# One kernel for a hybrid attention layer on eight cores: a new order in the sparse heads, the fold copies and the first loads

### What does this kernel compute?

```python
h = rmsnorm(x, norm_g)                        # x: 1024 tokens x 2048
proj = h @ w_in                               # one projection, split into the parts of two head groups
(sb_q, sb_k, sb_v, sb_gate, dq, dk, dv, dsa_gate, iq, ik, iw) = parts
o_sb = stick_breaking_attention(sb_q, sb_k, sb_v)                    # 8 heads x 128
o_sb = head_rmsnorm(o_sb) * silu(sb_gate)
q_d, k_d, v_d = partial_rope(dq), partial_rope(dk), dv               # 8 query heads, 2 key heads
q_i, k_i, w_i = partial_rope(iq), partial_rope(ik), iw * 16 ** -0.5  # 16 heads x 64
o_dsa = dsa_sparse_attention(q_d, k_d, v_d, q_i, k_i, w_i)           # top 256 keys of each query
#   scores = q k * scale, softmax over the chosen keys, times v
o_dsa = head_rmsnorm(o_dsa) * silu(dsa_gate)
x = x + concatenate([o_sb, o_dsa]) @ w_out
return rmsnorm(x, final_g)
```

### Which lines change?

It has five parts.

- Start: the weights of the two sparse key heads for the first four chunks are laid out chunk by chunk, loaded in three pieces (`load_pair`) between the token loads, and split one chunk at a time (four steps of 128x256 instead of two of 128x512). The first half of the tokens of chunk 0 is split before the indexer's weights, and TensorE takes all three sums of that half before the other half. The small constants are loaded only after four sums of squares.
- Folds: from the second fold on, ScalarE and VectorE copy its first part out of PSUM one step later in their lists (`COPY_FOLDS`).
- Sparse heads, buffers: eight raw buffers for the output weights, where there were four, and two PSUM places for a head's output (`o_ps`), where there was one. The transposed stick-breaking heads go into the places of the transposed weights (`tr`).
- Sparse heads, who does what: of each transposed weights or values, VectorE copies the first half and ScalarE the second; VectorE did both.
- Sparse heads, order: high parts of the transposed heads (`split_sb`, `split_m`) stand ahead of the exp (`softmax`) in ScalarE's list, lowest scores of head 2 stand ahead of the mix of head 0 in VectorE's, and the splits of the output weights come two units later.

Besides, the pieces of an unused option (low parts on GpSimd) go, and two semaphores are one. The diff, cut to its core:

```diff
@@ -242,6 +245,10 @@
 
 
 ITEMS = split_items()
+OPENING = [("p", 0), ("pair", 0), ("x", 0)]
+assert ITEMS[:len(OPENING)] == OPENING and JOINT_KV == KV_HEADS + 1
+FIRST_PAIR = WU.index(("pair", 0, 0))
+PAIR_LOADS = 3
 
...
@@ -351,7 +351,7 @@
 COPY_FOLDS = {}
 for e_ in range(FOLDS):
     at_ = END["fold", e_]
-    COPY_FOLDS.setdefault(at_ - 2 + (SPLIT if e_ == 0 else 2), []).append(FOLD_PARTS * e_)
+    COPY_FOLDS.setdefault(at_ + (2 if e_ == 0 else 1), []).append(FOLD_PARTS * e_)
     COPY_FOLDS.setdefault(at_ + (SPLIT if e_ == 0 else 1), []).append(FOLD_PARTS * e_ + 1)
...
@@ -365,6 +365,7 @@
 KEYS_SPLIT_AT, QUERIES_AT, MARK_AT = 12, 11, 13
 GATES_AT = 6
 OUT_EARLY = 10
+SMALL_AFTER = 4
 WARM_UPS = 14
 KEYS_AT = 10
 TOGETHER = list(range(ALONE + 1, ST))
...
@@ -545,6 +546,19 @@
             r, uses, _ = RAW_BUFFER[SLOT[item]]
             return raw[r], raw_in[r], 16 * uses
 
+        def pair_cols(k):
+
+            return slice(k * KV_HEADS * P, (k + 1) * KV_HEADS * P)
+
+        def pair_raw(k):
+
+            return raw_of(("w", FIRST_PAIR))[0][:, pair_cols(k)].rearrange("p (n c) -> p n c", n=KV_HEADS)
+
+        def pair_split(tile, k):
+
+            slots = tile[:, RING[1][0] * PIECE:(RING[2][0] + 1) * PIECE]
+            return slots.rearrange("p (n c) -> p n c", n=KV_HEADS)[:, :, k * P:(k + 1) * P]
+
         def piece(p):
 
...
@@ -626,6 +640,10 @@
                     return a["w_kv"][blk - JOINT_KV, part]
                 return a[{"own": "w_own", "fold": "w_fold"}[which]][blk, part]
 
+            def load_pair(k):
+                tile, cols = raw_of(("w", FIRST_PAIR))[0], slice(pair_cols(k).start, pair_cols(k).stop if k + 1 < PAIR_LOADS else UNIT)
+                sp.dma_start(tile[:, cols], a["w_pair"][0][:, cols]).then_inc(pair_in[k], 16)
+
             for i, item in enumerate(RAW_ITEMS):
                 if item == ("w", 0):
                     continue
@@ -634,26 +652,25 @@
                     sp.dma_start(dst, source(*item)).then_inc(came_in, 16)
                     continue
                 r, _, before = RAW_BUFFER[i]
+                if item == ("w", FIRST_PAIR):
+                    continue
                 if before is not None:
                     last = RAW_ITEMS[before]
                     if last[0] == "w" and WU[last[1]][0] == "fold":
                         sp.wait_ge(piece_done, OF_UNIT[last[1]] + 1)
                     elif SPLIT_BY[last]:
                         sp.wait_ge(lo_made, SPLIT_BY[last])
-                    if POOL_SPLIT_BY[last]:
-                        sp.wait_ge(pool_lo_made, POOL_SPLIT_BY[last])
                     if last[0] == "x":
                         sp.wait_ge(sq_made, last[1] + 1)
                 src = source(*item)
                 dst = raw[r][:]
                 if item == ("x", 0):
                     sp.dma_start(dst[:, 0:HALF], src[:, 0:HALF]).then_inc(early_in, 16)
+                    load_pair(0)
                     sp.dma_start(dst[:, HALF:SEQ], src[:, HALF:SEQ]).then_inc(raw_in[r], 16)
                     continue
-                if item == ("w", PARTS["ik"]):
-                    sp.dma_start(dst[:, 0:PIECE], src[:, 0:PIECE]).then_inc(pair_in, 16)
-                    sp.dma_start(dst[:, PIECE:UNIT], src[:, PIECE:UNIT]).then_inc(raw_in[r], 16)
-                    continue
+                if item[0] == "x" and item[1] < PAIR_LOADS:
+                    load_pair(item[1])
                 if item[0] == "w":
                     dst = raw[r][:, 0:unit_width(item[1])]
                 if item[0] == "w" and WU[item[1]][0] == "rows":
...
@@ -702,8 +719,8 @@
                     sp.dma_start(sparse.v_t[:], proj[B_DV]).then_inc(sparse.v_in, 16)
                 if k == GATES_AT + X_RAW:
                     sp.wait_ge(gates.gated, 1)
-                    sp.dma_start(gates.gate[:], a["head_g"].partition_broadcast(P)).then_inc(gates.gains_in, 16)
-                if OUT_EARLY <= k < OUT_EARLY + OUT_RAW:
+                    sp.dma_start(gates.gate[:], a["head_g"].partition_broadcast(P)).then_inc(gates.gate_in, 16)
+                if OUT_EARLY <= k < OUT_EARLY + RAW:
                     load_out(k - OUT_EARLY)
...
@@ -715,6 +732,7 @@
             nc.gpsimd.memset(ones[:], 1.0).then_inc(ones_set, 1)
             nc.gpsimd.memset(eps[:], EPS).then_inc(ones_set, 1)
             nc.gpsimd.memset(half_power[:], -0.5).then_inc(ones_set, 1)
+            pool.wait_ge(sq_added, SMALL_AFTER)
             pool.dma_start(ident[:], a["ident"]).then_inc(small_in, 16)
             pool.dma_start(freq[:], a["inv_freq"]).then_inc(small_in, 16)
             pool.dma_start(sign[:], a["sin_sign"]).then_inc(small_in, 16)
...
+            def token_half(n, half):
+                src = raw_of(("x", n))[0]
+                return nc.scalar.activation(y_hi[half][:, n, :], src[:, half * HALF:(half + 1) * HALF], ACT.Copy, scale=g[:, n:n + 1])
+
+            def opening():
+
+                act.wait_ge(g_in, 16)
+                act.wait_ge(early_in, 16)
+                token_half(0, 0).then_inc(early_hi, 1)
+                split_hi("p", 0)
+                split_hi("pair", 0)
+                act.wait_ge(*raw_of(("x", 0))[1:])
+                token_half(0, 1).then_inc(hi_made, 1)
+                square(0)
 
             def square(n):
                 src, came_in, count = raw_of(("x", n))
...
+
+            def token_half(n, half):
+                src = raw_of(("x", n))[0]
+                return nc.vector.scalar_tensor_tensor(y_lo[half][:, n, :], src[:, half * HALF:(half + 1) * HALF], g[:, n:n + 1],
+                                                      y_hi[half][:, n, :].bitcast(F32), ALU.mult, ALU.subtract)
+
+            def opening():
+
+                dve.wait_ge(early_hi, 1)
+                token_half(0, 0).then_inc(early_lo, 1)
+                split_lo("p", 0)
+                split_lo("pair", 0)
+                dve.wait_ge(hi_made, AT["x", 0] + 1)
+                token_half(0, 1).then_inc(lo_made, 1)
 
             def make_diagonals():
                 dve.wait_ge(col_ready, 1)
...
@@ -1474,12 +1498,15 @@
             def joint():
 
                 to = [acc[0], acc[1], rel1[:].rearrange("p s n -> p (s n)")]
+                pe.wait_ge(early_lo, 1)
+                wait_piece(0)
+                block_chunk(to[0], 0, 0, False, only=0)
+                pe.wait_ge(lo_made, LO_AT["pair", 0] + 1)
+                for n in range(1, JOINT_KV):
+                    block_chunk(to[n], 0, n, False, only=0)
+                pe.wait_ge(lo_made, LO_AT["x", 0] + 1)
                 for n in range(JOINT_KV):
-                    wait_piece(n)
-                    for half in range(2):
-                        if n == 0:
-                            pe.wait_ge(*((lo_made, LO_AT["x", 0] + 1) if half else (early_lo, 1)))
-                        block_chunk(to[n], 0, n, False, only=half)
+                    block_chunk(to[n], 0, n, False, only=1)
                 for k in range(1, KT):
                     for n in range(JOINT_KV):
                         p = JOINT_KV * (k // QUARTER) + n
...
@@ -1813,7 +1840,7 @@
 
 
 PASSES = DSA_HEADS + SB_HEADS
-OUT_RAW = 4
+OUT_RAW = 8
 OUT_SPLIT = 6
 OUT_PARTS = D_MODEL // UNIT
 SB_PASSES = list(range(DSA_HEADS, PASSES))
@@ -1861,7 +1888,7 @@
     w = [work, lent.left]
     o_sq, ssq, var, half_power, rstd = head.o_sq, head.ssq, head.var, head.half_power, head.rstd
     low, den, inv, spare = head.low, head.den, head.inv, head.spare
-    wo_raw = lent.raw
+    wo_raw = lent.raw + [sb(f"wo_raw{r}", [P, UNIT]) for r in range(RAW, OUT_RAW)]
     m = [sb(f"m{r}", [P, P]) for r in two]
...
@@ -1875,7 +1902,7 @@
     k_hi = [head.k_hi, sb("k_hi1", [P, SEQ], F32R)]
     k_lo = [head.k_lo, sb("k_lo1", [P, SEQ], F32R)]
     tr = [between[0][:, c * HALF:(c + 1) * HALF].rearrange("p (j s) -> p j s", s=P) for c in two]
-    o_ps, m_t = between[1][:, 0:P], between[1][:, HALF:SEQ]
+    o_ps, m_t = [between[1][:, c * HALF:c * HALF + P] for c in (1, 0)], between[1][:, HALF:HALF + P]
     sb_sums = acc[:].rearrange("p s n -> p (s n)")
     COLS = D_MODEL // HALF
...
@@ -1897,6 +1924,10 @@
     def m_turn_of(p):
 
         return SB_BATCHES + p if p < DSA_HEADS else (p - DSA_HEADS) // QUAD
+
+    def copies(kind, n):
+
+        return TURNED[kind, n, 0] // 2 + 1
 
     def batch(b):
 
@@ -1915,16 +1946,18 @@
             sp.dma_start(wo_raw[u % OUT_RAW][:], a["w_out"][chunk, part]).then_inc(wo_in[u % OUT_RAW], 16)
 
         def rest():
-            for u in range(OUT_RAW, OUT_RAW + OUT_LENT):
+            sp.wait_ge(sums_valued, KT)
+            for u in range(RAW, RAW + 2):
                 load_out(u)
-            sp.wait_ge(sums_valued, KT)
             sp.dma_start(v_t[1][:], proj[KV_BLKS - 1]).then_inc(v_in[1], 16)
-            for u in range(OUT_RAW + OUT_LENT, 2 * OUT_RAW):
+            for u in range(RAW + 2, OUT_RAW):
                 load_out(u)
             sp.wait_ge(gates.gated, 2)
```

(139 more changed lines are left out.)

77 lines of the change are left out of this document (21 added, 56 removed).

### What did one profiled run look like?

One profiled execution on the slowest core, in us unless ns is written; L12 is line 12 of the kernel. 1 busy time (PEld: TensorE's weight loads), 2 busy tenths in 40 slices (PEclk: granted clock), 3 DMA queues, 4 the chain that ended last, 5 costly groups with the idle time before them and its releaser, 6 DMA issues.

```text
span 647.5 us, 8742 instructions; the slowest of 8 cores (636.6 to 647.5 us)
## 1 busy us (share of the span) xinstructions
PE 611.8 (94%) x3285; PEld 520.7 (80%) x3285; DVE 463.4 (72%) x669; ACT 320.4 (49%) x499; POOL 57.7 (9%) x74
## 2 busy tenths in 40 slices
PE   8999999999999999998999999999999999699983
PEld 6888867878777878887889889899889988587762
DVE  4998396657776654626488787699999955667675
ACT  6966485667776651312456555323222334444553
POOL 2000010000000011031100000000202041000000
PEclk8999999999999999999899999999999999899998
DMA  7976689998999998684741372287347421643583
GB/s 240 282 201 203 207 259 293 289 302 239 293 301 288 296 248 305 192 240 158 203 134 34 104 255 85 93 217 269 130 158 248 142 74 66 221 137 131 181 276 95
DMA packets 42026, 130.88 MB, mean 202 GB/s; under 512 B 4592, under 2 KB 11392, under 8 KB 41472
## 3 DMA queue, kind: packets, MB, share of 16 engines
q1 hardware_dynamic: 37520, 115.69, 58.0%
q0 software_dynamic: 4176, 14.50, 6.2%
q10 hardware_dynamic: 288, 0.14, 0.1%
HBM read 117.00 MB, written 13.17 MB: 201 GB/s over the span
## 4 chain that ended last, share of the span: by engine, by line
PE 58%; DVE 18%; issue 10%; DMA 8%; ACT 3%; POOL 1%; SPq 0%; POOLq 0%; DVEq 0%; ACTq 0%
PE acc L1423 8%; PE acc L1424 8%; PE acc L1426 7%; DVE w_lo L1101 4%; DVE work L1315 3%; PE acc_own L1432 3%; DVE best L1313 3%; PE acc_own L1433 3%; PE acc_own L1434 3%; PE acc L1604 3%; PE acc L1603 3%; PE acc L1602 3%; DVE s_x_lo L1302 2%; PE acc_own L1615 2%; PE acc L2199 2%
## 5 line engine op out<-in xcount | busy, mean ns | idle before, releaser
L1101 DVE TENSOR_TENSOR w_lo<-raw,w_hi 128x512 fp32r<-128x512 f32 x141 | 95.5, 691 | 50.8 <-ACT w_hi L853 50.1
L853 ACT ACTIVATE w_hi<-raw 128x512 fp32r<-128x512 f32 x141 | 87.8, 631 | 66.2 <-PE acc L1426 35.8
L1423 PE MATMUL acc<-y,w_hi 128*128 128x512 f32 (+3 forms) x240 | 86.4, 360 | 2.8 <-DVE y L1118 1.7
L1424 PE MATMUL acc<-y,w_hi 128*128 128x512 f32 (+3 forms) x240 | 85.5, 356 | 0.0
L1426 PE MATMUL acc<-y,w_lo 128*128 128x512 f32 (+3 forms) x208 | 73.0, 351 | 0.0
L1432 PE MATMUL acc_own<-w_hi,own_hi 128*128 128x512 f32 x160 | 64.9, 406 | 3.1 <-DVE w_lo L1101 3.1
L1602 PE MATMUL acc<-s_w_hi,s_x_hi 128*128 128x512 f32 (+1 forms) x192 | 67.0, 349 | 0.8 <-DVE s_x_lo L1302 0.8
L1604 PE MATMUL acc<-s_w_hi,s_x_lo 128*128 128x512 f32 (+1 forms) x192 | 66.5, 347 | 0.0
L1603 PE MATMUL acc<-s_w_lo,s_x_hi 128*128 128x512 f32 (+1 forms) x192 | 66.4, 346 | 0.0
L1433 PE MATMUL acc_own<-w_lo,own_hi 128*128 128x512 f32 x160 | 63.4, 396 | 0.0
L1434 PE MATMUL acc_own<-w_hi,own_lo 128*128 128x512 f32 x160 | 63.3, 396 | 0.0
(11 more groups left out here) (336 smaller groups left out, 1243.0 us busy)
## 6 DMA issues: line engine op xcount, KB each, us to landing
raw<-in_w_own SPq DMA_DIRECT2D x54, 512.0 KB, 6.9
raw<-in_w_out SPq DMA_DIRECT2D x32, 512.0 KB, 4.7
raw<-in_w_fold SPq DMA_DIRECT2D x16, 512.0 KB, 5.5
s_x_raw<-in_x_nat SPq DMA_DIRECT2D x16, 512.0 KB, 4.9
s_v_raw<-in_w_sbv SPq DMA_DIRECT2D x16, 512.0 KB, 5.2
left<-in_w_own SPq DMA_DIRECT2D x15, 512.0 KB, 6.5
folded<-fold_out POOLq DMA_DIRECT2D x8, 768.0 KB, 6.3
raw<-folded SPq DMA_DIRECT2D x12, 512.0 KB, 7.0
```

The lines of the kernel that those rows point to most:

```text
L853: nc.scalar.activation(w_hi[r][:, 0:width], src[:, cols], ACT.Copy).then_inc(hi_made, 1)
L1101: nc.vector.tensor_tensor(w_lo[r][:, 0:width], src[:, cols], w_hi[r][:, 0:width].bitcast(F32), ALU.subtract).then_inc(lo_made, 1)
L1423: nc.tensor.matmul(out, w_hi[r][:, cols], high, start=k == 0, stop=False)
L1424: mm = nc.tensor.matmul(out, w_hi[r][:, cols], low, start=False, stop=is_ik(p) and k == KT - 1)
```

### How long did it take before?

| What | Value |
|---|---|
| median of 3 runs | 648.86 us (648.26 to 649.42) |
| the profiled execution: its own time | 649.26 us |
| its span, slowest core (core 1) | 647.5 us |
| spans of the eight cores | 636.6 to 647.5 us |
| PE, DVE, ACT, POOL busy on core 1 | 611.8, 463.4, 320.4, 57.7 us |
| chain that ended last, by engine | PE 58%, DVE 18%, issue 10%, DMA 8%, ACT 3% |

### What did the forecast say?

TensorE was taken to set the end. Gains of 4.0 + 2.7 + 2.0 + 1.0 + 0.5 = 10.2 us, less 1.8 us for new ScalarE waits, gave 8.4 us, to 640.5 us, range 636.5 to 645.5.

### What happened to the run time?

New time over old: 0.9739, so faster.

The changed kernel takes 0.9739 of the time before, with a 95% interval of 0.9709 to 0.9769: 2.6% faster, by that ratio 632 us where the kernel before takes 648.86 us. Its profiled execution took 632.50 us, with a span of 630.7 us on its slowest core (core 3; the eight cores took 623.1 to 630.7 us). The forecast was 640.5 us with a range down to 636.5 us: right in its direction, too small by half.

A forecast was written before the change was run, and what follows sets the result against it.

The forecast's parts named there:

- TensorE sets the end: Whole kernel: TensorE is busy 611.8 of 647.5 us, so the change wins only where TensorE waits or runs slowly.
- the wait of 5.6 us for the low parts: Sparse heads, second batch of transposed stick-breaking heads: the new order keeps 1.6 us of TensorE's wait and takes off 4.0.
- the lower clock behind it: Sparse heads, products behind the long wait: clock at 0.51 of full speed; 2.7 us return if the wait is short.
- the second PSUM place: Sparse heads: a second place for a head's output takes away 2.0 of the 2.2 us of waits behind the mixes.
- ScalarE's share of the copies: Sparse heads: ScalarE now copies half of every transposed head; 1.8 us given back for new waits on it.
- eight buffers: Tail: ScalarE waited 3.04 us for one output weight; eight buffers should be worth 1 us to TensorE.
- the fold copies: Folds: the moved copies out of PSUM count as zero.
- the start: Start: VectorE and ScalarE, which bound the tokens of chunk 1, get as much work as before; gain of 0.5 us.
- the tail's term: Tail: the 1.0 us that the forecast took for eight output-weight buffers.
- the rebate of 1.8 us: Sparse heads: the 1.8 us taken off the gain for new waits on ScalarE, which copies half of every transposed head.

### Why was the prediction wrong?

The main cause of the 16.9 us is the order of work in two engines' lists, ScalarE's and VectorE's, in the rounds of the sparse heads, together with eight instead of four buffers for the output weights. With those two, and without the other changes to that stage (a second PSUM place, copies shared between the engines), the rounds took 52.0 us and the tail 28.7 us, as in the changed kernel (52.1 and 28.7), against 62.4 and 31.9 us before; such a kernel, with the folds, the start, the places of the transposed heads and the order of the loads as changed, took 631.0 to 632.8 us.

**That TensorE sets the end and the change can win only where it waits or runs slowly: right.** In the rounds and the tail of core 1 TensorE waited 13.2 us before (5.6, 2.2, 1.1, 1.0, 0.9, 0.9, 0.8, 0.4, 0.3), and 3.5 us after on core 3. The difference is 9.7 us; with 2.1 us for the clock (below) it is 11.8 of the 13.5 us by which rounds and tail got shorter.

**That the wait of 5.6 us for the low parts shrinks to 1.6 and the lower clock behind it goes, 4.0 + 2.7 us: right, in cause and size.** Afterwards the wait was 1.5 us, and the sixteen value products took 1.95 us instead of 3.48. The two moves that the forecast named (high parts ahead of the exp, weight splits later) took the rounds of the kernel before from 62.4 to 55.7 us, 6.7 us: 4.6 us of waits, on every core, and 2.1 us of clock. The forecast's 2.7 us for the clock came from core 1, where it was 2.8; the median of the cores is less. Each move alone took 2.3 us of waits off, but the clock came back in full only with both: alone the moves gave 2.3 and 2.8 us in all, and after waits of 3.7 and 3.3 us the clock still fell, on most cores. In the kernel before, core 1, the transposes, the high part, the low part and TensorE's next step were these:

```profile
553.36 0.60 PE L2207 MATMUL acc<-ident,stage 128*128 128x128 f32 x4
...
559.51 0.58 ACT L1972 ACTIVATE a_m_hi<-acc 128x512 fp32r<-128x512 f32 x1
560.12 0.69 DVE L2071 TENSOR_TENSOR a_m_lo<-acc,a_m_hi 128x512 fp32r<-128x512 f32 x1 [1.79 <-ACT a_m_hi L1972]
...
560.96 0.45 PE L2213 MATMUL acc<-ident,a_m 128*128 128x128 f32 x1 [5.59 <-DVE a_m_lo L2071]
```

The Trainium skill, "PSUM — Partial Sum Buffer", section "Engine vs sequencer instructions", says that the queues of ScalarE and VectorE are strictly first in, first out. By that rule a ready operation can't pass a blocked one; the trace agrees, with a high part at 559.51 us for transposes that had ended at 553.96, while ScalarE sat idle for 3.29 us ahead of the exp that stood before it.

**That the second PSUM place gives 2.0 us: wrong in cause.** With one place instead of two the changed kernel's rounds took 52.0 us, and with one place and all copies on VectorE 52.0 us too. The waits behind the mixes were real (2.2 us), and with one place 1.4 us of them stayed. But what shortened the rounds by the last 3.7 us, from 55.7 to 52.0, was the rest of the new order: mixes ahead of the weight splits, the lowest score of head 2 ahead of the first mix, the transposed heads' new places, and the loads' new order, which on the old lists, with eight buffers, left the rounds at 62.6 us. TensorE's waits in the rounds fell by 2.8 us of these 3.7, from 6.0 to 3.2. Which of these parts carries how much was not tried apart. The forecast put 2.0 us on a part worth nothing and left out what else stood in the rows: 1.1 us for the sum of the first half (`g_gate`) and 1.0 us for an exp.

**That ScalarE's share of the copies costs 1.8 us in new waits: wrong.** With both copies on VectorE the rounds took 51.9 us against 52.1; the copies are neither a cost nor a gain. The forecast took this off without any row that showed ScalarE near the end of a wait; in the page before it was busy for 49% of the span.

**That eight buffers give 1.0 us in the tail: wrong in size, and the largest missing term.** The tail got 3.2 us shorter. With eight buffers alone it fell from 31.9 to 28.0 us; with the later weight splits alone it grew to 35.2; the two together give 28.7. So in the new order the buffers are worth 6.7 us (35.4 us with four), and without them the whole kernel kept about half its gain, 0.9856 of before (0.9788 to 0.9924). TensorE's waits in the tail were 2.3 us before, 5.1 us in the new order with four buffers and 0.4 us with eight (medians of the cores). The signs stood in the trace before. These are the waits of core 1 of the kernel before from 600 us on, ScalarE's and TensorE's:

```profile
ACT a_wo_hi L1982 <- DMA raw<-in_w_out: 6.9, 8, 3.0
...
ACT w_hi L1982 <- DMA raw<-in_w_out: 1.9, 3, 1.4
```

```profile
PE sc L2232 <- DVE a_wo_lo L2081: 0.9, 1, 0.9
PE acc_own L2232 <- DVE w_lo L2081: 0.9, 1, 0.9
PE sc L2232 <- DVE w_lo L2081: 0.8, 2, 0.5
```

ScalarE waited 8.8 us for loads in eleven pieces, of which the forecast saw the one of 3.04 us, and TensorE 2.6 us for the weights that came of it. In the busy time of the same core from 545 to 555 us, two lines show what four buffers cost further up:

```profile
545.00:550.00 5.00, 4.05 (x29) 3.40 (x27) 4.04 (x13) 1.12 (x4) 1.53 (x2) 1.00 0.00 1
550.00:555.00 5.00, 4.00 (x25) 3.40 (x24) 3.78 (x8) 5.00 (x8) 0.00 (x0) 1.00 0.00 0
```

The last two columns are the DMA share and GB/s: 0.00 for ten microseconds. The queue's own waits on that core, 525 to 648 us (total, times, longest), show why: it waited for low parts of weights, which free a buffer, once for 10.5 us, and that wait ended at 553.16.

```profile
SPq L1915 <- DVE a_wo_lo L2081: 51.3, 18, 10.5
```

The changed kernel moved 336 and 405 GB/s in those stretches.

**That the fold copies give nothing: wrong by about 1.4 us.** With the copies at their old places the stretch of the folds took 68.3 us, at their new ones 66.1 (65.6 to 66.1 in four kernels). Part comes back in the rows behind, so that about 1.4 us is left on average: from the first fold product to the first stick-breaking product the six kernels with old places took 162.5 to 163.7 us and the four with new ones 161.2 to 162.3. Between the two kernels themselves it is about 1 us. The trace before showed waits there, core 1 from 233 to 345 us:

```profile
PE acc L1570 <- DVE w_lo L1089: 3.1, 2, 2.3
PE acc_own L1432 <- DVE w_lo L1101: 1.1, 1, 1.1
```

The first line is two waits. One, of 0.8 us in the midst of the folds (267 us), is on every core of all six kernels with the old places and on no core of the four with the new ones: that one went. The other, of 2.3 us at 306 us, lies behind the folds and stayed (1.5 us on core 3 in the kernel after). The 0.8 us are less than the 2.2 us by which the stretch got shorter; the rest was not traced. Nor was it tried why part comes back; TensorE's wait for the indexer's queries there grew on core 3 from 1.0 us before to 2.1 us after.

**That the start gives 0.5 us: it gives nothing that stands out.** The joint stage is 0.7 us shorter and its first product comes 1.0 us later (9.4 instead of 8.4 us; but one kernel with the old start had 9.4 too), so that the sums of squares start at 76.0 instead of 76.2 us; kernels with the old start reached that point at 75.8 to 76.6 us, kernels with the new one at 76.0 to 77.3.

**The sum.** It had 10.2 us less 1.8. Measured by stages it is 6.7 (waits and clock, by the two moves) + 3.6 (rest of the rounds) + 3.2 (tail) + about 1.4 (folds) = 14.9 of the 15.7 us by which the last output product came earlier. The step that failed most is the tail's term, 1.0 for 3.2; next are the rebate of 1.8 us, which nothing in the rows asked for, the rest of the rounds, 2.0 for 3.6 and put down to the wrong part, and the folds, 0 for 1.4.

### What carries over to other kernels?

When an operation is late in an engine that works through its list in order, look in the lists of all engines between the data and the waiting one: here one move gave 2.3 us, the other 2.8, and both 6.7. The waits added up (2.3 and 2.3 of them, 4.6 with both), and the lower clock behind the wait went only when it was down to 1.4 us. And moving work to later had to be paid for with buffers (without them the tail took back 3.3 us). Add up all waits of a stage, the small ones and those of the feeding engines too; a DMA share of 0.00 ahead of a stage that waits for loads is a sign that buffers are missing, and the queue's own waits confirm it. And take a second place or a shared copy for a gain only if the engine that it frees is the one that ends the wait: here both were worth nothing.

### What did the runs show of the hardware?

TensorE's clock has two levels, 1.2 and 2.4 GHz. How long it stayed at the lower one behind the long wait differed between cores that had waited equally long. These are the sixteen value products behind the wait, on the eight cores of otherwise like kernels, and the rounds without TensorE's waits in them (medians):

| Wait for the low part | Sixteen value products | Rounds without waits |
|---|---|---|
| 5.6 us (kernel before) | 2.42 to 3.48 us | 51.9 us |
| 3.7 us (high parts ahead of the exp) | 2.00 to 3.50 us | 51.9 us |
| 3.3 us (weight splits later) | 1.95 to 3.35 us, two cores at 1.95 | 51.3 us |
| 1.4 us (both) | 1.95 us on all cores | 49.8 us |

In the stretch of 5 us behind the wait the granted clock was 0.51 on core 1 of the first kernel and 0.50 on core 7 of the second, the lower level, and 0.79 on core 4 of the third, where the higher level came back in the midst of the products; on core 6 with both moves it was 1.00. So the clock cost no less after 3.7 us than after 5.6 (2.1 us by the last column), somewhat less after 3.3 and nothing that shows after 1.4. The Trainium skill, "TensorE: Matmul & The Clock Gate", section "What's actually happening", states that "the default state is throttled, and activity releases the throttle"; by that rule a long wait is paid once as idle time and once more as slow products behind it; these runs agree for waits of 3.3 us and more, though not on every core, and show no second price for 1.4 us.
